# A decoder step on one core: the activations of the own tokens gathered earlier, their running sum in two PSUM banks, and two more output groups taken through the turning banks

### What does this kernel compute?

```python
def one_block(xt):
    q = (xt @ w_q).reshape(PEER_BLOCK, PEER_HEADS, 2, PEER_HALF)
    s = jnp.einsum('thpc,hpnc->thpn', q, keys).astype(jnp.float32)
    ...
    gate = jax.nn.softmax(sc, axis=-1)
    act = jax.nn.gelu(jnp.einsum('thkd,td->thk', e_u[eidx], xt).astype(jnp.float32))
    w = (gate * act).astype(xt.dtype)
    return jnp.einsum('thk,thkd->td', w, e_v[eidx])
...
y_prompt = rms_norm(hp, norm_final_g)
y_sample = rms_norm(hs, norm_final_g)
```

### What does the change do?

- The activations of the own tokens: `LEAD` goes from 56 to 248, five per dense block from the first block on (three before), and the rest follow a list (`ACTS_BY`): before, each row was followed by one activation, 56 choices ahead; now 5 follow each 9 rows up to row 256, then 10 each 9 rows until all 512 are gathered behind row 370. Activations are multiplied by the gate 128 at a time, not 32.
- The rows: the first is added 16 blocks later (`FIRST_ROWS`), and late blocks add 3 instead of 2.75. 233 rows instead of 231 are added before the output stage.
- The running sum of an own tile is held in PSUM banks 4 and 5 (`OWN_BANK`), from the first row of a tile (for the first tile from the row at which the gate work has left those banks) to its last, which writes to `own_acc` in SBUF.
- The output groups: four of the ten halves of the dense tiles keep a bank open over all quads instead of six, so six groups a quad instead of four are added to `acc` by VectorE. Two banks take turns, as before.
- Loads of experts 4 and 5 are issued among the hidden blocks; only the first four are split there, as before.
- Final norm: its scratch and statistics are doubled, and the order of tiles changes.

```diff
--- before.py
+++ after.py
@@ -53,15 +53,17 @@
 HALF = 16
 QUAD = 4
 TURN = GATE1 + 8
-EARLY = [TURN, TURN + 1, TURN + 10, TURN + 11]
+EARLY = [TURN, TURN + 1, TURN + 10, TURN + 11, TURN + 20, TURN + 21]
 NQUAD = PK // QUAD
-ACTS = 32
-LEAD = 56
+ACTS = HK
+LEAD = 248
+LEAD_EACH = 5
 POOL_LOWS = (DENSE0 - GATE0) * QUADS_EACH
 OWN_READY = DENSE0 + 4
-FIRST_ROWS = OWN_READY + 12
-KEPT_BANKS = 6
-OUT = [(NT, 0, None), (4, 0, 0), (4, 1, 1), (NT, 1, None), (5, 0, 2), (7, 0, None), (5, 1, 3), (6, 0, 4), (7, 1, None), (6, 1, 5)]
+FIRST_ROWS = OWN_READY + 28
+OWN_BANK = 4
+TURN_BANK = 6
+OUT = [(NT, 0, None), (4, 0, 0), (NT, 1, None), (6, 0, None), (4, 1, 1), (6, 1, None), (7, 0, None), (5, 0, 2), (7, 1, None), (5, 1, 3)]
 OGRP = len(OUT)
 EACH = [k for k in range(OGRP) if OUT[k][2] is None]
 
@@ -90,10 +92,11 @@
         return 0
     early = min(g, GATE1 + 6) - FIRST_ROWS + 1
     late = max(0, min(g, NB - 4) - GATE1 - 6)
-    return early + late * 11 // 4
+    return early + late * 3
 
 
 ROWS1 = rows_due(NB)
+PSUM_ROWS = GATE1 + 1 - FIRST_ROWS
 
 
 def rows_due_out(qd, k):
@@ -103,6 +106,7 @@
 
 ROWS0 = GATE1 + 7 - FIRST_ROWS
 ROW_SLOT = [i % 4 if i < ROWS0 else i % 8 if i < ROWS1 else i % 8 + (4 if i % 8 >= 4 else 0) for i in range(PICKY * HK)]
+ACTS_BY = [min(PICKY * HK, max(LEAD + (i + 1) * 5 // 9, 3 * HK + (i + 1 - 2 * HK) * 10 // 9)) for i in range(PICKY * HK)]
 ROW_LANE = [k if k < 4 else 4 + k % 4 for k in ROW_SLOT]
 
 
@@ -296,6 +300,7 @@
     vr = sb("vr", [128, 2, D])
     act_in = sb("act_in", [128, 2, TD])
     gate_in = sb("gate_in", [128, 2, TD])
+    at_vh0 = cursor[0]
     vh0 = sb("vh0", [128, QUAD, D], F32R)
     vl0 = sb("vl0", [128, QUAD, D], F32R)
     w0a = sb("w0a", [128, 2, 2 * TD], F32R)
@@ -335,7 +340,7 @@
         part, k = divmod(ROW_SLOT[i], 4)
         return rows_a[:, k, :] if part == 0 else rows_b[:, k, :] if part == 1 else rows_c[:, k, :] if k < 3 else row_d[:, :]
 
-    Y_ORDER = [0, 1, 2, 3, 4, 5, 7, 6, NT]
+    Y_ORDER = [0, 1, 2, 3, 6, 4, 7, 5, NT]
 
     def slot(t):
 
@@ -346,7 +351,8 @@
         return own_acc[:, t, :] if t < PICKY else acc[:, slot(t), :]
     cursor[0] = common
     yo = sb("yo", [128, 2, D])
-    ysq = sb("ysq", [128, D])
+    ysq = sb("ysq", [128, 2, D])
+    assert cursor[0] <= at_vh0
 
     ps = nc.alloc_psum_tensor("ps", [128, 8, 512], F32)
 
@@ -1489,7 +1495,7 @@
             if g == PICKED + 1:
                 operand_high(e, 0)
                 operand_high(e, 1)
-            if g - 4 in EARLY:
+            if g - 4 in EARLY[:QUAD]:
                 expert_high(e, EARLY.index(g - 4))
 
     def split_low(e, g):
@@ -1507,7 +1513,7 @@
                                 ALU.mult).then_inc(sem("c_low"), 1)
 
     def h_pool(e):
-        rows = 0
+        rows = acts = 0
         for g in range(GATE1):
             if g == GATE0 - 1:
                 operand_low(e, 0)
@@ -1522,14 +1528,25 @@
                 for k in range(2):
                     e.wait_ge(sem(f"hid_out_{k}"), PK // 2 * 16)
             if OWN_READY <= g:
-                for i in range(3 * (g - OWN_READY), 3 * (g - OWN_READY) + 3):
+                for i in range(LEAD_EACH * (g - OWN_READY), LEAD_EACH * (g - OWN_READY + 1)):
                     if i < LEAD:
                         act_fetched(e, i)
+                        acts += 1
             while rows < rows_due(g + 2):
-                picked_fetched(e, rows)
+                row_fetched(e, rows)
                 rows += 1
+        for i in range(acts, LEAD):
+            act_fetched(e, i)
+        acts = LEAD
+        for i in range(rows):
+            for k in range(acts, ACTS_BY[i]):
+                act_fetched(e, k)
+            acts = max(acts, ACTS_BY[i])
         for i in range(rows, PICKY * HK):
-            picked_fetched(e, i)
+            row_fetched(e, i)
+            for k in range(acts, ACTS_BY[i]):
+                act_fetched(e, k)
+            acts = max(acts, ACTS_BY[i])
 
     def sel_of(t, k):
 
@@ -1659,9 +1676,9 @@
                 gates_low(n)
             if not quads and g + 2 < NB:
                 dense_split_low(e, g + 2)
-            if g - 2 in EARLY:
+            if g - 2 in EARLY[:QUAD]:
                 expert_gated(e, EARLY.index(g - 2))
-            if g - 6 in EARLY:
+            if g - 6 in EARLY[:QUAD]:
                 expert_low(e, EARLY.index(g - 6))
             while rows < rows_due(g):
                 row_added(e, rows)
@@ -1680,7 +1697,7 @@
                 n = qd * len(EACH) + EACH.index(k)
                 j = EACH.index(k)
                 need(e, "added", n - 1 if qd < NQUAD - 1 or j < 2 else (NQUAD - 1) * len(EACH) + EACH[j - 2] + 1)
-                bank = KEPT_BANKS + n % 2
+                bank = TURN_BANK + n % 2
                 opens, closes = True, True
             else:
                 opens, closes = qd == 0, qd == NQUAD - 1
@@ -1700,7 +1717,7 @@
         e.wait_ge(sem("added"), (NQUAD - 1) * len(EACH) + EACH[-1] + 1)
         e.wait_ge(sem("stacked"), 1)
         for h in range(2):
-            i = nc.tensor.matmul(ps[0:SAMPLE, KEPT_BANKS + h, :], stack[:, :], acc[:, slot(NT), h * 512:(h + 1) * 512], start=True, stop=True)
+            i = nc.tensor.matmul(ps[0:SAMPLE, TURN_BANK + h, :], stack[:, :], acc[:, slot(NT), h * 512:(h + 1) * 512], start=True, stop=True)
         i.then_inc(sem("s_sum"), 1)
 
     def o_pe(e):
@@ -1733,10 +1750,10 @@
                 e.wait_ge(sem("row_used"), (t + 1) * HK)
             else:
                 e.wait_ge(sem("added"), (NQUAD - 1) * len(EACH) + max(k for k in range(OGRP) if OUT[k][0] == t) + 1)
-            need(e, "y_rstd", i)
+            need(e, "y_rstd", i - 1)
             if i == 0:
                 e.wait_ge(sem("w_lo"), PK)
-            nc.scalar.activation(ysq[0:p, :], whole(t)[0:p, :], ACT.Square, accum_out=ssq[0:p, 0:1]).then_inc(sem("y_ssq"), 1)
+            nc.scalar.activation(ysq[0:p, i % 2, :], whole(t)[0:p, :], ACT.Square, accum_out=ssq[0:p, i % 2:i % 2 + 1]).then_inc(sem("y_ssq"), 1)
 
     def act_fetched(e, i):
 
@@ -1760,17 +1777,12 @@
         e.indirect_dma_start(row_slot(i), None, v_w.rearrange("a b d -> (a b) d"),
                              bass.IndirectOffsetOnAxis(ap=where[:, t, 0, c:c + 1], axis=0)).then_inc(sem(f"row_in_{ROW_LANE[i]}"), 16)
 
-    def picked_fetched(e, i):
-        row_fetched(e, i)
-        if i + LEAD < PICKY * HK:
-            act_fetched(e, i + LEAD)
-
     def o_pool(e, ch):
         for i, t in enumerate(Y_ORDER):
             p = width(t)
             e.wait_ge(sem("y_ssq"), i + 1)
-            need(e, "y_scaled", i)
-            rsqrt_mean(ch, ssq[0:p, 0:1], rst[0:p, 0:1], 1.0 / D, p, 0, 1).then_inc(sem("y_rstd"), 1)
+            need(e, "y_scaled", i - 1)
+            rsqrt_mean(ch, ssq[0:p, i % 2:i % 2 + 1], rst[0:p, i % 2:i % 2 + 1], 1.0 / D, p, i % 2, i % 2 + 1).then_inc(sem("y_rstd"), 1)
 
     def expert_gated(e, b):
         e.wait_ge(sem(f"act_in_{b % 2}"), (b // 2 + 1) * 16)
@@ -1795,7 +1807,7 @@
         t, h, bank = OUT[k]
         c = slice(h * 512, h * 512 + 512)
         if bank is None:
-            bank = KEPT_BANKS + (qd * len(EACH) + EACH.index(k)) % 2
+            bank = TURN_BANK + (qd * len(EACH) + EACH.index(k)) % 2
         e.wait_ge(sem("output"), qd * OGRP + k + 1)
         if qd == 0 and k == EACH[0]:
             need_again(e, "acc_in_0", 32)
@@ -1815,8 +1827,12 @@
             e.drain()
         e.wait_ge(sem(f"row_in_{ROW_LANE[i]}"), lane_count(i) * 16)
         need(e, "row_used", i)
-        nc.vector.scalar_tensor_tensor(own_acc[:, t, :], row_slot(i), own_act[:, t, c:c + 1], own_acc[:, t, :],
-                                       op0=ALU.mult, op1=ALU.add).then_inc(sem("row_used"), 1)
+        if i == PSUM_ROWS:
+            e.wait_ge(sem("c_free"), QUADS)
+        held = banks(OWN_BANK, 2)
+        before = own_acc[:, t, :] if i <= PSUM_ROWS or c == 0 else held
+        after = own_acc[:, t, :] if i < PSUM_ROWS or c == HK - 1 else held
+        nc.vector.scalar_tensor_tensor(after, row_slot(i), own_act[:, t, c:c + 1], before, op0=ALU.mult, op1=ALU.add).then_inc(sem("row_used"), 1)
 
     def scaled_out(e, i):
         t = Y_ORDER[i]
@@ -1826,7 +1842,7 @@
         e.wait_ge(sem("y_rstd"), i + 1)
         if i >= 2:
             e.wait_ge(sem(f"y_out_{i % 2}"), i // 2 * 16)
-        nc.vector.scalar_tensor_tensor(yo[0:p, i % 2, :], whole(t)[0:p, :], rst[0:p, 0:1], fgain[0:p, :],
+        nc.vector.scalar_tensor_tensor(yo[0:p, i % 2, :], whole(t)[0:p, :], rst[0:p, i % 2:i % 2 + 1], fgain[0:p, :],
                                        op0=ALU.mult, op1=ALU.mult).then_inc(sem("y_scaled"), 1)
 
     def o_dve(e):
@@ -1852,7 +1868,7 @@
             scaled_out(e, i)
         e.wait_ge(sem("s_sum"), 1)
         for h in range(2):
-            nc.vector.tensor_copy(acc[0:SAMPLE, slot(NT), h * 512:(h + 1) * 512], ps[0:SAMPLE, KEPT_BANKS + h, :]).then_inc(sem("s_whole"), 1)
```

(5 more changed lines are left out.)

### What does the profiler show before the change?

The page is one execution under the profiler, slowest core; times in us unless marked ns, Lnnn a source line. Parts: engine busy times, 40 slices in busy tenths (PEclk is TensorE's granted clock), DMA queues, the critical chain, the costliest instruction groups (busy, mean ns, idle before and its releaser), DMA issues.

```text
span 3616.7 us, 49058 instructions
## 1 busy us (share of the span) xinstructions
PE 3411.4 (94%) x18442; PEld 2863.7 (79%) x18442; DVE 2357.4 (65%) x4264; ACT 1146.6 (32%) x2180; POOL 1784.7 (49%) x1334
## 2 busy tenths in 40 slices
PE   8999999999999999999999998888889988898898
PEld 5666647779988888888999998888878776677786
DVE  2333222521199999668899856655658877887896
ACT  2222112221133333367777632222222222222222
POOL 0000000011145555477634467777768888888751
PEclk9999989999999999999999999999999999999999
DMA  6000113011144444447869798888889988998994
GB/s 224 0 0 0 68 47 126 30 53 42 36 149 140 149 140 141 146 136 207 248 205 280 239 337 306 298 275 293 301 295 330 320 305 298 320 320 302 343 369 157
DMA packets 396630, 720.90 MB, mean 199 GB/s; under 512 B 188192, under 2 KB 206120, under 8 KB 395368
## 3 DMA queue, kind: packets, MB, share of 16 engines
q1 hardware_dynamic: 158696, 411.44, 32.4%
q0 software_dynamic: 90112, 268.76, 21.6%
q10 hardware_dynamic: 147600, 37.75, 4.7%
HBM read 598.47 MB, written 120.34 MB: 199 GB/s over the span
## 4 chain that ended last, share of the span: by engine, by line
PE 74%; POOL 16%; issue 5%; DMA 2%; DVE 1%; ACT 1%; SPq 0%; ACTq 0%; DVEq 0%; POOLq 0%
PE ps L1347 47%; PE ps L470 13%; POOL own_act L1746 8%; PE ps L1695 5%; POOL rows_a L1760 4%; POOL rows_c L1760 3%; PE ps L1387 2%; POOL row_d L1760 1%; PE ps L1363 1%; PE ps L464 1%; DMA xres<-x 1%; ACT uh L1405 1%; PE ps L542 1%; PE ps L1099 0%; PE ps L486 0%
## 5 line engine op out<-in xcount | busy, mean ns | idle before, releaser
L1347 PE MATMUL ps<-xdh,uh 128*128 128x288 f32 x2304 | 691.5, 300 | 63.9 <-issue 51.7
L1746 POOL DMA_INDIRECT own_act<-hidden_of_own_tokens,where x512 | 624.2, 1219 | 163.9 <-issue 152.4
L1347 PE MATMUL ps<-xdl,uh 128*128 128x288 f32 x2304 | 687.8, 299 | 0.0
L1347 PE MATMUL ps<-xdh,ul 128*128 128x288 f32 x2304 | 687.5, 298 | 0.0
L1347 PEld LDWEIGHTS ps<-xdh,uh 128*128 128x128 f32 x2304 | 441.7, 192 | 71.6 <-issue 57.2
L1760 POOL DMA_INDIRECT rows_a<-v_w,where x275 | 359.3, 1306 | 260.8 <-DVE own_acc L1818 190.0
L1818 DVE SCALAR_TENSOR_TENSOR own_acc<-rows_a,own_act,own_acc 128x1024 f32<-128x1024 f32 x275 | 353.1, 1284 | 163.5 <-DMA rows_a<-v_w,where 156.9
L1347 PE MATMUL ps<-xoh,uh 128*128 128x512 f32 x1152 | 452.7, 393 | 4.9 <-issue 4.7
L1347 PE MATMUL ps<-xol,uh 128*128 128x512 f32 x1152 | 449.1, 390 | 0.0
L1347 PE MATMUL ps<-xoh,ul 128*128 128x512 f32 x1152 | 448.4, 389 | 0.0
L1497 POOL TENSOR_TENSOR ul<-ur,uh 128x1024 fp32r<-128x1024 f32 x102 | 265.1, 2599 | 368.5 <-ACT uh L1405 368.5
(11 more groups left out here) (276 smaller groups left out, 6155.5 us busy)
## 6 DMA issues: line engine op xcount, KB each, us to landing
ur<-u_t SPq DMA_DIRECT2D x171, 512.0 KB, 4.4
vr<-v_w SPq DMA_DIRECT2D x128, 512.0 KB, 5.7
u_third<-u_t SPq DMA_DIRECT2D x85, 512.0 KB, 4.6
gates<-gs ACTq DMA_DIRECT2D x9, 4096.0 KB, 31.6
hidden_after_gelu<-hid_f SPq DMA_DIRECT2D x128, 288.0 KB, 4.8
act_in<-hidden_after_gelu SPq DMA_DIRECT2D x128, 288.0 KB, 6.0
gate_in<-gates SPq DMA_DIRECT2D x128, 288.0 KB, 6.9
hidden_of_own_tokens<-hid_o SPq DMA_DIRECT2D x128, 256.0 KB, 2.2
```

Of the source, the lines that this page charges most:

```text
L1347: i = nc.tensor.matmul(ps[:, h_bank(g, k), 0:w], lhsT, rhs, start=(m == 0), stop=(m == len(parts) - 1))
L1746: e.indirect_dma_start(own_act[:, t, c:c + 1], None, hid_own, bass.IndirectOffsetOnAxis(ap=where[:, t, 1, c:c + 1], axis=0), element_offse ...
```

### How fast was the old version?

| | |
|---|---|
| median of 3 runs | 3629.38 us (3620.75 to 3630.78) |
| profiled execution, own time | 3618.55 us |
| its span | 3616.7 us |
| TensorE busy | 3411.4 us (94%) |
| VectorE busy | 2357.4 us (65%) |
| ScalarE busy | 1146.6 us (32%) |
| GpSimd busy | 1784.7 us (49%) |
| DMA, mean over the span | 199 GB/s |

### Faster or slower?

Run time went down by 3.7%.

The changed kernel takes 3493.44 us (median of 3, 3492.94 to 3494.12) against 3629.38: ratio 0.9632, 95% interval 0.9609 to 0.9655. That is 136 us less, more than the range allowed for. The profiled executions differ by 125.4 us (3616.7 to 3491.3), and the first and last matmuls of the output stage split that difference. Each of the next two fences, the kernel before and then the changed one, shows two groups of output matmuls (duration min/median/max in ns, then first and last start in us): the stage begins with the first start of the lower line and ends with the last start of the upper one.

The account below looks back on a forecast made before the run. GpSimd's gathers were taken to set the pace. Minus 50 us in the hidden blocks, minus 30 in the output stage, 2 or 3 from the doubled tail and nothing for the PSUM sum: together 82 us, 3548 us, range 3510 to 3612.

Parts of the forecast that it names:

- the running sum in PSUM is worth nothing: Output stage: a sum with one operand in PSUM takes what other sums take, so the move was priced at nothing.
- The mean of a gather, 1.4 to 1.5 us with its gap: GpSimd's gathers: 1.40 us each in late hidden blocks, 1.5 us in the output stage before row 370.
- the forecast of 3548: Whole kernel: 82 us saved together, giving 3548 us, range 3510 to 3612.
- The output stage: Output stage: fifteen quads at 29, fifteen at 26, two at 25.4, about 876 against 908 us, minus 30 us.
- 29 us a quad: Output stage before row 370: 9.3 rows bring over 19 gathers, at 1.5 us about 29 us a quad.
- VectorE as the next limit: Output stage behind row 370: two added sums a quad, 0.68 us each, so VectorE needs about 26.1 us a quad.
- The hidden blocks: Late hidden blocks: about 7.4 us a block instead of 8.1 over 70 blocks, minus 50 us.
- DMA as the next limit: Late hidden blocks: gathers want 6.5 us, but DMA limits next, so about 7.4 us a block.
- The direction: Whole kernel: faster, chance 0.83, against 0.07 for the same and 0.10 for slower.
- the gathers set the pace in both stages: Late hidden blocks want 7.7 us of gathers each; in the output stage VectorE waits for rows, TensorE for VectorE's splits.

### Why was the prediction wrong?

**The main cause.** The kernel is faster mainly because VectorE's running sum of the own tiles no longer reads two tensors from SBUF. GpSimd was held up when it started a gather while VectorE read two: between 2700 and 3000 us, in the output stage, an activation gather took 1.34 us before and 1.05 us with the sum in PSUM. The gathers set the pace of the rows, the rows that of VectorE, and VectorE's splits that of TensorE, which made 1143 matmuls in those 300 us before and 1243 after. Four runs carry it. With everything as changed but the sum in SBUF the kernel took 3546.23 us (ratio 0.9779, a gather 1.37 us), 53 us more than with the sum in PSUM. With the list of gathers as before and the sum in PSUM, with the four open banks, it took 3506.35 us (0.9654), 124 of the 136 us. Two runs that leave the accumulation out part the read from the write: reading two tensors from SBUF and writing to PSUM took 3548.62 us, reading one from PSUM and writing to SBUF 3490.96 us, so the read decides. The Trainium skill, "SBUF — State Buffer", section "Who interferes with whom", says that a VectorE instruction with two SBUF inputs contends with a GpSimd instruction that reads SBUF, because its second input comes through an interface that both share; these runs agree for a gather whose list of places lies in SBUF, 1.35 against 1.05 us.

**What failed.** The prediction said that the running sum in PSUM is worth nothing, since a sum with an operand in PSUM takes what other sums take. The premise is right: 1284 ns before and 1285 ns after. The conclusion looked at the engine that does the sum, not at the one whose gathers it holds up. The mean of a gather, 1.4 to 1.5 us with its gap, was carried over into the sum as a constant, although it was a result of what VectorE did beside it. The term put at nothing measured 53 us, 42.2 of them in the output stage (888.8 us with the sum in SBUF, 846.6 with it in PSUM). With the sum in SBUF, as if that term were nothing, the kernel took 3546.23 us, next to the forecast of 3548. That nearness is partly luck: in the profiled execution of that run the stages ahead of the output gave 29.8 us where 50 were forecast, and the output stage 42.8 where 30 were.

**The output stage.** Predicted minus 30 us, measured minus 85. I reckoned 29 us a quad as long as activations were still gathered, by 19 gathers of 1.5 us. That fits the sum in SBUF, where 300 us of that part held 1126 matmuls at 112 a quad, 29.8 us a quad; in the changed kernel they held 1243, 27.0 us a quad. The stage before was also longer than I took it for, 931.6 us and not 908, and that is 23.6 of the 55 us missed.

**VectorE as the next limit.** I put 26.1 us a quad behind the last activation, for 62 added sums of 0.68 us. There 266 matmuls fill 60 of 60 us, 25.3 us a quad, with VectorE busy 59.27: the sums just fit. With the sum in SBUF, four open banks against six are 3546.23 against 3537.94 us, intervals that overlap, so a price was not found.

**The hidden blocks.** Predicted minus 50 us, measured minus 38.6, and the agreement is luck: it hides two errors. I let a late block go from 8.1 to 7.4 us, with DMA as the next limit. It went from 7.83 us (2942 matmuls between 2180 and 2660 us before, 48 a block) to 6.58 (3066 between 2180 and 2600 us after). DMA pressed less than I thought: between 2180 and 2360 us, at a DMA share of 1.00 to 1.02, blocks took 6.86 us, and the later ones ran at 6.33 us, with 386 GB/s and TensorE busy 60 of 60 us. And I overlooked that 38 leftover activations are issued ahead of a row that VectorE waits for at the end of the gate work: TensorE lost 34.2 us in one wait. With them spread over the following rows the kernel took 3477.85 us, against 3493.44.

**What was right.** The direction, that the gathers set the pace in both stages, and that moving activations to an earlier stage helps: with the sum in SBUF and six open banks the earlier gathers gave 92 us (ratio 0.9756). They are the smaller part in either order, since on top of the sum in PSUM they gave 13 us more (3506.35 to 3493.44; the intervals of the two overlap), where the sum in PSUM on top of them gave 53. The two parts do not add, 92 and 124 against 136 together. I read this as both relieving GpSimd, with little left to gain once TensorE is busy 97% of the span. The two early loads and the doubled tail stood in all these runs; their share was not tried.

### What carries over to other kernels?

Where GpSimd's gathers set the pace, look at what VectorE reads while they are made: the mean time of a gather is not a constant, and moving one of VectorE's two SBUF inputs to PSUM can free GpSimd without changing VectorE's own time (here 53 us of the kernel, with 1284 and 1285 ns for one sum). Price a move of an operand for every engine that shares its path, not for the engine that uses it. And two changes that relieve the same engine are to be measured one at a time, since each alone may show most of the gain.

### What did the runs show of the hardware that was not expected?

- A gather of 128 places on GpSimd took 0.93 to 0.96 us, with 0.30 us between two, if no VectorE operation with two SBUF tensors was running when it started; an operation that began later did not lengthen it. Started during one, it took up to 4.04 us. VectorE's own sum stayed at 1284 and 1285 ns.
- Whether the running sum was written to SBUF or PSUM made no difference that shows to the activation gathers: 1.37 and 1.35 us with two SBUF reads, 1.05 and 1.05 us with one.
- DMA of the one core moved 386 GB/s at a share of 1.01 in the later hidden blocks, with rows of 4 KB and loads in flight; the highest of the 40 slices of the page before was 369 GB/s.
